# Preparation steps 9, 10 and 11 of the scan at other ticks, and the gate's operations behind them

## The diff under test

Steps 9, 10 and 11, those of pair 3, run at ticks 10, 14 and 17 in place of 9, 12 and 15. Their decays and scaled keys follow. Pair 3's blocks are turned at tick 18 in place of 16, the gate's tanh is at tick 19 in place of 17 (what VectorE makes from it a tick later), its sums at 21 in place of 20 and the bonus at 23 in place of 22. Nothing else differs.

```diff
-STEPS_AT = {1: 6, 4: 7, 6: 8, 9: 9, 12: 10, 15: 11}
-CENTRED_AT = {2: 7, 5: 8, 7: 9, 10: 10, 13: 11}
-BY_DECAYS_AT = {3: 7, 8: 9, 11: 10, 14: 11}
+STEPS_AT = {1: 6, 4: 7, 6: 8, 10: 9, 14: 10, 17: 11}
+CENTRED_AT = {2: 7, 5: 8, 8: 9, 12: 10, 15: 11}
+BY_DECAYS_AT = {3: 7, 9: 9, 13: 10, 16: 11}
 TURNED_AFTER = {7: ((1, 0),), 17: ((2, 0), (2, 1))}
 TURNED_BEFORE = {9: ((1, 1),), 30: ((3, 0), (3, 1))}
-BLOCKS_TURNED_AT = {7: 2, 16: 3}
-GATE_TANH_AT, GATE_SUMS_AT, BONUS_AT, POST_SCALE_AT = 17, 20, 22, 42
+BLOCKS_TURNED_AT = {7: 2, 18: 3}
+GATE_TANH_AT, GATE_SUMS_AT, BONUS_AT, POST_SCALE_AT = 19, 21, 23, 42
```

## The program it belongs to

```
def step(S, inp):
    w_t, k_t, v_t, r_t, kk_t, akk_t = inp
    S = (S * w_t[..., None, :]
         - jnp.einsum('zbhvk,zbhk->zbhv', S, kk_t)[..., None] * akk_t[..., None, :]
         + v_t[..., :, None] * k_t[..., None, :])
    return S, jnp.einsum('zbhvk,zbhk->zbhv', S, r_t)
_, ys = lax.scan(step, S0, xs)
y = ys[0] + jnp.flip(ys[1], axis=1)
y = (y - mu) * lax.rsqrt(var + GN_EPS) * heads(gn_w) + heads(gn_b)
bonus = jnp.einsum('bthn,zbthn,hn->bth', heads(rf), heads(kt), r_k)[..., None] * heads(vf)
mixed = concatenate([y_att * silu(g_att), (y + bonus) * silu(g_rwkv)])
x = x + gate[:, None, :] * rms_norm(einsum('btm,md->btd', mixed, w_out), g_post)
```

## Baseline

| | before |
|---|---|
| median of 3 runs | 566.49 us (563.28 to 592.83) |
| profiled execution | 566.65 us |
| its span, slowest core (core 7) | 564.8 us, cores 557.2 to 564.8 |
| TensorE matmul busy | 473.8 us (84%) |
| VectorE busy | 360.3 us (64%) |
| ScalarE busy | 213.2 us (38%) |
| GpSimd busy | 218.6 us (39%) |
| granted TensorE clock, core 7 | 0.950 |

### Its profile

How to read it: one execution, slowest core, us unless ns; L and a number is a source line. 1 busy time by engine, 2 the same in 40 slices (tenths; PEclk the granted TensorE clock), 3 DMA queues, 4 the chain that set the end, 5 groups by cost and what they waited for, 6 DMA issues and landing times.

```text
span 564.8 us, 10568 instructions; the slowest of 8 cores (557.2 to 564.8 us)
## 1 busy us (share of the span) xinstructions
PE 473.8 (84%) x4314; PEld 381.4 (68%) x4314; DVE 360.3 (64%) x620; ACT 213.2 (38%) x460; POOL 218.6 (39%) x298
## 2 busy tenths in 40 slices
PE   0379999999999975488878998779898899999973
PEld 0146789899999954355546786667686777668851
DVE  3487464665738149676738687898889644274543
ACT  4444473333243214346413552355543312222211
POOL 0030047444444011000089704994499489600000
PEclk9989999999999989689968998899999999999995
DMA  8999312534342270511202321011103303003000
GB/s 242 301 305 299 126 39 76 160 120 158 107 118 79 80 226 13 164 32 30 55 2 75 103 66 29 2 30 30 30 1 108 118 2 113 2 1 114 3 2 37
DMA packets 23969, 50.80 MB, mean 90 GB/s; under 512 B 2032, under 2 KB 13808, under 8 KB 23920
## 3 DMA queue, kind: packets, MB, share of 16 engines
q1 hardware_dynamic: 23920, 50.12, 28.0%
HBM read 44.34 MB, written 5.77 MB: 89 GB/s over the span
## 4 chain that ended last, share of the span: by engine, by line
PE 31%; DVE 16%; POOL 7%; issue 3%; ACT 2%; DVEq 0%; POOLq 0%; ACTq 0%
PE PS L1648 5%; POOL XS L1181 3%; POOL TMP L1179 3%; PE PS L1247 3%; PE PS L1392 2%; PE PS L1657 2%; PE PS L1913 2%; DVE INV L1195 2%; DVE MX L1309 2%; PE PS L1635 2%; PE PS L1371 2%; DVE INV L1315 1%; PE PS L928 1%; PE PS L1120 1%; PE PS L1073 1%
## 5 line engine op out<-in xcount | busy, mean ns | idle before, releaser
L718 PE MATMUL PS<-HH,SPLIT 128*128 128x390 f32 x528 | 105.5, 330 | 2.2 <-ACT HH L369 1.1
L718 PEld LDWEIGHTS PS<-HH,SPLIT 128*128 128x128 f32 x528 | 86.4, 191 | 7.5 <-issue 7.2
L1181 POOL TENSOR_TENSOR XS<-XS,TMP 128x31 f32<-128x31 f32 (+15 forms) x124 | 74.6, 602 | 9.7
L1179 POOL TENSOR_TENSOR TMP<-NT,XS 128x31 f32<-128x31 f32 (+15 forms) x124 | 69.0, 556 | 9.7
L299 POOL TENSOR_TENSOR SPLIT<-WR,SPLIT 128x1024 fp32r<-128x1024 f32 x11 | 27.0, 2455 | 105.8 <-ACT SPLIT L355 105.8
L1574 DVE TENSOR_TENSOR PLACE<-PS,RH 128x512 f32<-128x512 f32 (+1 forms) x60 | 37.1, 633 | 37.2 <-PE PS L1648 37.1
L718 PE MATMUL PS<-HL,SPLIT 128*128 128x390 f32 (+1 forms) x264 | 57.3, 326 | 0.9 <-DVE HL L573 0.9
L597 DVE SCALAR_TENSOR_TENSOR X<-PS,PRM,X 128x128 f32<-128x128 f32 x72 | 19.4, 343 | 45.4 <-ACT X L393 45.4
L1648 PE MATMUL PS<-PLACE 128*128 128x128 f32 x288 | 43.3, 292 | 2.0 <-DVE PLACE L1574 2.0
L718 PEld LDWEIGHTS PS<-HL,SPLIT 128*128 128x128 f32 x264 | 43.3, 190 | 1.5 <-DVE HL L573 1.5
L608 DVE RECIPROCAL X<-X 128x1024 f32<-128x1024 f32 (+1 forms) x6 | 36.1, 6012 | 12.6 <-ACT X L403 12.6
(11 more groups left out here) (268 smaller groups left out, 1030.0 us busy)
## 6 DMA issues: line engine op xcount, KB each, us to landing
WR<-in_w_slots SPq DMA_DIRECT2D x19, 512.0 KB, 6.2
LEFT<-in_w_ada SPq DMA_DIRECT2D x24, 256.0 KB, 9.0
keys<-X SPq DMA_DIRECT2D x8, 576.0 KB, 4.0
KR<-keys SPq DMA_DIRECT2D x12, 384.0 KB, 3.6
X<-in_xt SPq DMA_DIRECT2D x8, 520.0 KB, 9.7
RSTD<-in_w_ada SPq DMA_DIRECT2D x4, 512.0 KB, 5.1
LEFT<-in_w_ada SPq DMA_DIRECT2D x4, 512.0 KB, 4.6
SA<-in_w_slots SPq DMA_DIRECT2D x8, 256.0 KB, 3.7
```

Of the source, the lines that this page charges most:

```text
L718: m = pe.matmul(PS[:, slot_banks(n) + b, 0:hi - lo], w[:, n % 2, k, :], h[:, k, lo:hi], start=(k == 0 and term == 0), stop=(k == KD - 1 an ...
L1179: link(pool.tensor_tensor(t, NT[:, j + 1:32, j].unsqueeze(2).broadcast_to((P, low, left)), XS[:, j, 0:left].unsqueeze(1).broadcast_to((P, ...
L1181: step = pool.tensor_tensor(XS[:, j + 1:32, 0:left], XS[:, j + 1:32, 0:left], t, ALU.add)
```

## Measured

Run time went up by 0.63%.

The kernel after the change took 568.65 us, the median of 7 runs (566.82 to 569.81), beside 565.26 us for the kernel before (median of 7). The ratio is 1.0063, with a 95% interval of 1.0033 to 1.0093: slower by 0.6%, about 3.6 us. In some executions of a kernel on eight cores one die's clock is lower than the other's; they are in the medians, and the ratios leave them out.

A forecast was written before the change was run, and what follows sets the result against it. Ticks 9 to 17 were taken as bound by TensorE and VectorE almost equally. 566.5 minus 1.5 plus 0.5 gave 565.5 us, rounded down to 565.2, between 561 and 570, with chance 0.95 for within 2%.

The forecast's parts named there:

- That TensorE keeps its clock of 1.00: Whole kernel: TensorE keeps its work and its granted clock of 1.00, so no time was put down for it.
- Minus 1.5 us for steps 10 and 11 in ticks whose VectorE has room: Ticks 9 to 15: VectorE holds up the rounds less, winning about a third of TensorE's 4.6 us idle time.
- Plus 0.5 us for the gate's sums one tick behind the ones: Gate's sums, one tick behind VectorE's ones instead of two: TensorE may pause at most about 1 us, likely 0.5.
- GpSimd's slack: Pair 3's substitution on GpSimd: starts some 3 to 5 us later, keeps 4 us or more of 9.4, costs nothing.
- The bias row: Fetched only once pair 3's blocks are turned, wanted three ticks later instead of four; a VectorE stall was a risk.

## Afterwards

### Why the prediction was wrong

The forecast was a small gain, 565.2 us from 566.5. The kernel before measured 565.26 us over seven runs, so the number itself was close to no change. The kernel became slower by 0.63% (0.33 to 0.93%), 568.65 us; this lies in the range of 561 to 570, and on the side that was not forecast. The loss was read from TensorE's time between its first matmul of tick 8 and that of tick 24, in the median of the eight cores: 78.95 us before the change and 83.1 after. The main cause is TensorE's clock: with step 9 moved from tick 9 to tick 10, TensorE pauses for 1.95 us in tick 9, and its granted clock falls to 0.50 (1.2 GHz of 2.4) for 6.8 us on every core. With step 9 alone put back, the clock stayed at 1.00 and the stretch took 80.45 us, 2.65 less. The second cause is the gate's sums, which wait for VectorE: with them one tick later the stretch took 81.45 us, 1.65 less.

- **That TensorE keeps its clock of 1.00.** This step failed, and it is the largest term, 2.65 us. The prediction looked at steps 10 and 11 and at GpSimd, and took the move of step 9 for a relief of VectorE in tick 7. It did not ask what TensorE would do in tick 9 without step 9's matmuls. On core 7 VectorE is in the transposes of tick 7 until about 392 us, adds step 9's decays, and makes the round's sum only at 393.25. TensorE is without work meanwhile, and the clock falls 0.3 us behind the end of that pause. A second pause of 0.84 us follows; on six of the eight cores the clock is down before it begins. With both pauses filled by 48 needless matmuls the clock stayed at 1.00 there on all eight cores, and ticks 8 and 9 took 12.5 us in place of 14.9. The Trainium skill, in "TensorE: Matmul & The Clock Gate", section "What's actually happening", says that the array's clock is gated to one of two levels by how busy it has been lately. The trace agrees: the levels are 0.50 and 1.00 only, and a round of 8 matmuls took 2.08 us at the low one and 1.16 at the other.
- **Minus 1.5 us for steps 10 and 11 in ticks whose VectorE has room.** This failed. With these two late, step 9 at its old place and the gate's sums two ticks behind the ones as before, the stretch took 78.85 us, beside 78.95 before the change. VectorE's room was read rightly, but the idle time of TensorE (6.47 us before, 6.68 with the two moved) only went to other ticks: behind tick 12 there are pauses of 1.45, 1.02, 1.25 and 0.57 us, 4.3 in all, where there were 0.89, 1.28, 0.55, 0.76 and 0.70, 4.2 in all.
- **Plus 0.5 us for the gate's sums one tick behind the ones.** The mechanism was right and the size was off: the prediction allowed at most about 1 us, the pause is 1.39 us, and with the sums a tick later the stretch was 1.65 us shorter. The ones are not a single operation away. They stand behind VectorE's last state update of tick 20 (0.97 us of waiting, 0.28 of work) and the gate's product (0.69).
- **GpSimd's slack.** This held. On core 7 the substitution of pair 3 started 5.7 us after tick 18's first matmul (452.3 and 446.6 us), where it had started 2.6 us after it (451.7 and 449.1), so 3.1 us later in the order of ticks as estimated. It still ended some 8 us ahead of its use. The substitution of pair 2 was done in time too: VectorE turned its inverses at 445.47 us without a wait.
- **The bias row.** VectorE's sum with it (1.22 us) began without a wait for it, so fetching it later cost nothing.

### What to carry to other kernels

When work is moved out of a tick, look at what it was covering there. Matmuls with all their inputs ready that stand beside a long VectorE operation keep TensorE's clock up as well as its time filled; here the fall behind a pause of 1.95 us cost 2.65 us beyond the pause itself. VectorE's ones at the end of one tick and TensorE's sums at the start of the next had no distance at all, though the tick numbers read as one apart. Where whole times spread by 1%, the time between two fixed instructions tells more: it agreed within 0.4 us from core to core, but for the cores whose clock fell, and separated terms of 1.65 and 2.65 us.

### What the runs showed of the hardware

A pause does not bring the clock down each time. In the kernel with step 9 back the pauses of tick 9 were 1.30, 0.30 and 0.41 us and the clock stayed at 1.00 on all eight cores. In the kernel after, and in the one with the gate's sums a tick later, the first pause of tick 9 was 1.95 us and the clock fell on all eight cores of both, on six of each before the second pause began. Yet in tick 6 of the kernel before every core paused for 2.6 us, and six of them had their clock low for 3.4 us behind it while cores 6 and 7 kept 1.00. With the pauses of tick 9 filled, core 1 had its clock low for 13.7 us from tick 16 on and lost 4.9 us by it; it fell at pauses of 1.02 and 1.25 us, which core 3 had too and passed at full clock. What decides that was not tried.
